# Input projection and four attention mixers of a hybrid layer merged into one block

## The edit

`mixer_stage` takes the place of the projection block and of the five mixer blocks behind it, and is one block. The projection's columns are cut into seven groups, ordered by what needs them, and TensorE works on mixer products between the groups. Products of the projection go through three banks of PSUM, and all are copied out by ScalarE. Rotary results go back over the projected columns, the stick-breaking arrays share memory with the softmax arrays, and small weights share memory with the output. ScalarE alone copies the transposes. The ten attention units come last and are the same, but the index-chosen one is first and the latent one last in each tile. The expert part takes its semaphores from the pool that was made for the long block.

```diff
--- before.py
+++ after.py
...
+IN_GROUPS = (("dsa_v", 360), ("sb_q", 512), ("dsa_q", 320), ("sb_v", 256), ("nsa_q", 384), ("cq", 416), ("k_slc", 268))
+IN_DSA_V, IN_SB_QK, IN_DSA_Q, IN_SB_V, IN_NSA_Q, IN_MLA, IN_NSA_K = range(7)
+TURN_PAIRS = ((IQ0, IQ1), (IK,), (SQ0, SQ1), (SK0, SK1), (DQ0, DQ1), (DK,), (NQ0, NQ1), (CMP,), (SLC, WIN),
+              (MQ, MQ + 1), (MQ + 2, MQ + 3), (MK, MK + 1), (MK + 2, MK + 3))
+TURN_BANKS = (3, 4, 5, 6, 7, 3, 4, 7, 1, 1, 4, 7, 6)
...
+        wuq = [y[:, 0, c * 384:(c + 1) * 384] for c in range(2)]
+        wukv = y[:, 1, 0:512]
+        mg = T[:, MQ + 4, :], T[:, MQ + 5, 0:P]
+        latT = T[:, MQ:MQ + 3, :]
...
+                def project(g):
+                    width = IN_GROUPS[g][1]
+                    wt = core.arrived(pe, g)[:, 0:DC * width].rearrange("p (c n) -> p c n", c=DC)
+                    for t in range(QT):
+                        u = QT * g + t
...
+                        for c in range(DC):
+                            mm = pe.matmul(ps[:, u % 3, 0:width], xT[:, c, t * P:(t + 1) * P], wt[:, c, :],
+                                           start=(c == 0), stop=(c == DC - 1))
...
+                        mm.then_inc(in_ready, 1)
+                def turn(i):
+                    for a, b in enumerate(TURN_PAIRS[i]):
+                        for t in range(QT):
+                            src = source(b, t)
+                            w = src.shape[1]
+                            mm = pe.transpose(ps[0:w, TURN_BANKS[i], (2 * a + t) * P:(2 * a + t + 1) * P], src, C["ident"])
+                    mm.then_inc(turned, 1)
+                def idx(i):
+                    qt, hh = divmod(i, IDX_HEADS)
+                    b, base = IQ0 + hh // 4, 32 * (hh % 4)
+                    if i >= 3:
+                        pe.wait_ge(relued, i - 2)
+                    pe.matmul(ps[:, (3, 4, 7)[i % 3], 0:S], T[base:base + 32, b, qt * P:(qt + 1) * P],
+                              T[base:base + 32, IK, :], start=True, stop=True, tile_position=(base, 0)).then_inc(scored, 1)
+                project(IN_DSA_V)
+                project(IN_SB_QK)
+                pe.wait_ge(idx_roped, 1)
+                turn(0)
+                turn(1)
+                project(IN_DSA_Q)
+                pe.wait_ge(projected, QT * (IN_SB_QK + 1))
+                turn(2)
+                turn(3)
+                pe.wait_ge(copied, 2)
+                for i in range(IDX_HEADS):
+                    idx(i)
+                project(IN_SB_V)
+                pe.wait_ge(copied, 4)
+                for hh in range(HEADS):
...
+                for i in range(IDX_HEADS, QT * IDX_HEADS):
+                    idx(i)
+                project(IN_NSA_Q)
+                pe.wait_ge(dsa_roped, 1)
+                pe.wait_ge(relued, QT * IDX_HEADS)
+                turn(4)
+                turn(5)
+                project(IN_MLA)
+                pe.wait_ge(scaled, HEADS)
+                for hh in range(HEADS):
+                    pe.wait_ge(soft, 2 * hh + 2)
+                    if hh >= 2:
+                        pe.wait_ge(bounded, hh - 1)
...
+                pe.wait_ge(nsa_q_roped, 1)
+                turn(6)
+                pe.wait_ge(copied, 5)
+                turn(7)
+                pe.wait_ge(copied, 6)
+                pe.wait_ge(cmp_loaded, 112)
+                pe.transpose(ps[:, 3, 0:CMP_LEN], pos_rows[:, :], C["ident"][0:CMP_LEN, 0:CMP_LEN]).then_inc(pos_turned, 1)
+                project(IN_NSA_K)
+                pe.wait_ge(in_ready, QT * n_in)
+                pe.sem_inc(core.used, 1)
+                pe.wait_ge(weighed, 2 * HEADS)
+                pe.wait_ge(bounded, HEADS)
+                for hh in range(HEADS):
+                    for qt in range(QT):
...
+                mm.then_inc(sb_done, 1)
+                pe.wait_ge(windows, 1)
+                for t in range(QT):
+                    pe.wait_ge(lat_normed, 2 * t + 2)
+                    if t:
+                        pe.wait_ge(projected, QT * n_in - 1)
+                    for c in range(3):
+                        mm = pe.transpose(ps[:, (3, 0)[t], c * P:(c + 1) * P], h[:, t, c * P:(c + 1) * P], C["ident"])
+                    mm.then_inc(lat_turned, 1)
+                pe.wait_ge(copied, 8)
+                for i in range(2):
+                    for j in range(CMP_LEN):
+                        mm = pe.matmul(ps[0:HD, (4, 7)[i], 0:N_CMP], cw1[i * HD:(i + 1) * HD, j, :],
+                                       zp[i * HD:(i + 1) * HD, j, :], start=(j == 0), stop=(j == CMP_LEN - 1))
+                mm.then_inc(hidden, 1)
+                pe.wait_ge(mla_loaded, 80)
+                pe.wait_ge(projected, QT * n_in - 2)
+                for t in range(QT):
+                    pe.wait_ge(lat_ready, t + 1)
+                    if t:
+                        pe.wait_ge(sb_copied, 1)
+                    for c in range(2):
+                        pe.matmul(ps[:, (3, 0)[t], 0:384], latT[:, c, t * P:(t + 1) * P], wuq[c], start=(c == 0), stop=(c == 1))
+                    pe.matmul(ps[:, (2, 5)[t], :], latT[:, 2, t * P:(t + 1) * P], wukv, start=True, stop=True).then_inc(up_ready, 1)
+                pe.wait_ge(nsa_k_roped, 1)
+                pe.wait_ge(projected, QT * n_in)
+                turn(8)
+                pe.wait_ge(gelued, 2)
+                pe.matmul(ps[:, 4, 0:N_CMP], cw2[:, 0:P], hid[:, 0, 0:N_CMP], start=True, stop=True)
+                pe.matmul(ps[0:N_CMP, 7, 0:HD], hid[:, 1, 0:N_CMP], cw2[:, P:P + HD], start=True, stop=True).then_inc(comped, 1)
+                pe.wait_ge(m_ready, 1)
+                pe.wait_ge(copied, 9)
+                turn(9)
+                pe.wait_ge(cmp_kept, 2)
+                turn(10)
+                turn(11)
+                pe.wait_ge(sb_copied, QT)
+                turn(12)
...
             @block.scalar
             def _(act):
+                def keep_columns(g):
+                    c0, width = COL[IN_GROUPS[g][0]], IN_GROUPS[g][1]
+                    for t in range(QT):
+                        u = QT * g + t
+                        act.wait_ge(in_ready, u + 1)
+                        act.activation(h[:, t, c0:c0 + width], ps[:, u % 3, 0:width], ACT.Copy).then_inc(projected, 1)
...
+                keep_columns(IN_DSA_V)
+                keep_columns(IN_SB_QK)
+                keep_turned(0)
+                keep_turned(1)
+                keep_columns(IN_DSA_Q)
+                keep_turned(2)
+                keep_turned(3)
+                for i in range(IDX_HEADS):
+                    relu(i)
+                keep_columns(IN_SB_V)
+                for hh in range(HEADS):
+                    act.wait_ge(sb_scored, hh + 1)
...
+                for i in range(IDX_HEADS, QT * IDX_HEADS):
+                    relu(i)
+                keep_columns(IN_NSA_Q)
+                for hh in range(HEADS):
+                    act.wait_ge(magnitude, hh + 1)
+                    act.activation(e[:, hh, :], e[:, hh, :], ACT.Exp, scale=-1.0).then_inc(sb_exped, 1)
+                for hh in range(HEADS):
+                    act.wait_ge(sb_exped, hh + 1)
+                    act.activation(e[:, hh, :], e[:, hh, :], ACT.Ln, bias=1.0).then_inc(logged, 1)
+                keep_turned(4)
+                keep_turned(5)
+                keep_columns(IN_MLA)
+                act.wait_ge(projected, QT * (IN_MLA + 1))
+                act.wait_ge(mla_loaded, 80)
+                for t in range(QT):
+                    for c0, w, k in ((0, 256, 0), (256, 128, 1)):
+                        act.activation(M[:, t, c0:c0 + w], h[:, t, c0:c0 + w], ACT.Square,
+                                       accum_out=mla_st[:, 2 * t + k:2 * t + k + 1]).then_inc(squared, 1)
+                keep_turned(6)
+                keep_turned(7)
+                act.wait_ge(meaned, 1)
+                act.activation(mla_st[:, 4:8], mla_st[:, 4:8], ACT.Sqrt).then_inc(rooted, 1)
+                for hh in range(HEADS):
+                    act.wait_ge(bounded, hh + 1)
+                    act.activation(e[:, hh, :], sp_[:, hh, :], ACT.Exp).then_inc(sb_weights, 1)
+                keep_columns(IN_NSA_K)
+                for t in range(QT):
+                    act.wait_ge(lat_turned, t + 1)
+                    act.activation(latT[:, :, t * P:(t + 1) * P],
+                                   ps[:, (3, 0)[t], 0:384].rearrange("p (c n) -> p c n", c=3), ACT.Copy).then_inc(lat_ready, 1)
+                act.wait_ge(hidden, 1)
+                for i in range(2):
+                    act.activation(hid[:, i, 0:N_CMP], ps[0:HD, (4, 7)[i], 0:N_CMP], ACT.Gelu_apprx_tanh).then_inc(gelued, 1)
+                keep_turned(8)
+                act.wait_ge(comped, 1)
+                act.activation(kcT[:, :], ps[:, 4, 0:N_CMP], ACT.Copy).then_inc(cmp_kept, 1)
+                act.activation(vc[:, :], ps[0:N_CMP, 7, 0:HD], ACT.Copy).then_inc(cmp_kept, 1)
+                act.wait_ge(projected, QT * n_in)
```

(173 more changed lines are left out.)

432 lines of the change are left out of this document (83 added, 349 removed).

## The computation

```
def hybrid_mixer(x, w_in, mla_q_norm, ...):
    h = split_columns(x @ w_in)
    y_a = mla_mixer(h['mla_cq'], h['mla_ckv'], h['mla_krope'], ...)   # latents up-projected, then attention
    y_b = nsa_mixer(h['nsa_q'], h['nsa_k_cmp'], ...)                  # compressed, selected and window keys, gated
    y_c = dsa_mixer(h['dsa_q'], ..., h['idx_q'], ...)                 # attention to the keys that an index chose
    y_d = stick_breaking_mixer(h['sb_q'], h['sb_k'], h['sb_v'])
    y = jnp.concatenate([y_a, y_b, y_c, y_d], axis=-1).reshape(B, S, N_GROUPS, D_GROUP)
    y = rms_norm(y, group_norm_g.reshape(N_GROUPS, D_GROUP)).reshape(B, S, D_MIX)
    return y @ w_out

# dsa_mixer, the routing: 64 keys kept for each query, of 8 index heads
    rel = jax.nn.relu(jnp.einsum('bqhd,bsd->bqhs', qi, k_idx))
    score = jnp.einsum('bqh,bqhs->bqs', wi, rel)
    score = jnp.where(k_pos[None, None, :] <= q_pos[None, :, None], score, NEG_INF)
    _, idx = lax.top_k(score, n_top)

# stick_breaking_mixer
    z = jnp.einsum('bqhd,bkhd->bhqk', qb, k) * scale
    log_1m = jnp.where(mask, jax.nn.log_sigmoid(-z), 0.0)
    after = lax.cumsum(log_1m, axis=3, reverse=True) - log_1m
    a = jnp.where(mask, jnp.exp(jax.nn.log_sigmoid(z) + after), 0.0)
    return jnp.einsum('bhqk,bkhd->bqhd', a, v)
```

## Where the time went without the edit

| | before |
|---|---|
| time, median of 3 runs (range) | 3366.96 us (3363.22 to 3371.71) |
| time of the profiled execution | 3360.43 us |
| its span | 3358.6 us |
| TensorE matmuls busy | 2268.9 us, 68% |
| VectorE busy | 1352.3 us, 40% |
| ScalarE busy | 458.0 us, 14% |
| granted TensorE clock, mean | 0.815 |
| first hybrid layer: projection | from 275.58 to 346.9 us |
| its mixers, up to the group norm | from 346.9 to 489.1 us |

### One profiled run, no edit

One profiled execution on the slowest core, in us unless ns is written; L12 is line 12 of the kernel. 1 busy time (PEld: TensorE's weight loads), 2 busy tenths in 40 slices (PEclk: granted clock), 3 DMA queues, 4 the chain that ended last, 5 costly groups with the idle time before them and its releaser, 6 DMA issues. The chain is left out here.

```text
span 3358.6 us, 28391 instructions
## 1 busy us (share of the span) xinstructions
PE 2268.9 (68%) x10555; PEld 1443.4 (43%) x10555; DVE 1352.3 (40%) x3227; ACT 458.0 (14%) x1237; POOL 1101.9 (33%) x1060
## 2 busy tenths in 40 slices
PE   6998578998998668996787237438277424750055
PEld 6853366856853465864587214112024102330011
DVE  0001551001001551004658953666715876088800
ACT  0000150000000140002227210010110102110000
POOL 0000000000000000000005775677765767668775
PEclk9998669998998669997898679759589767885567
DMA  6433203434433203433346999999999999998998
GB/s 215 150 138 124 74 14 118 150 139 153 157 139 123 74 7 125 150 138 102 126 139 271 409 407 409 405 348 409 409 409 409 384 410 409 409 409 316 395 409 346
DMA packets 319801, 833.66 MB, mean 248 GB/s; under 512 B 32729, under 2 KB 127633, under 8 KB 319664
## 3 DMA queue, kind: packets, MB, share of 16 engines
q0 software_dynamic: 152064, 553.72, 41.9%
q1 hardware_dynamic: 167600, 278.13, 24.1%
HBM read 830.12 MB, written 1.05 MB: 247 GB/s over the span
## 5 line engine op out<-in xcount | busy, mean ns | idle before, releaser
L1747 POOL DMA_INDIRECT arena<-in_f_u,arena x528 | 594.9, 1127 | 1982.6 <-POOLq L163 1790.5
L1899 DVE CUSTOM_DVE_ANT_0 arena<-arena 128x1024 f32<-128x1024 f32 x528 | 637.3, 1225 | 108.6 <-DMA arena<-in_f_u,arena 95.8
L272 PE MATMUL ps<-xT,arena 128*128 128x256 f32 x2816 | 615.4, 382 | 17.3 <-DMA arena<-in_ffn_w 13.8
L1754 POOL DMA_INDIRECT arena<-in_f_v,arena x528 | 506.8, 960 | 250.6 <-issue 139.9
L272 PEld LDWEIGHTS ps<-xT,arena 128*128 128x128 f32 x2816 | 539.5, 192 | 93.1 <-DMA arena<-in_ffn_w 14.2
L2310 PE MATMUL ps<-arena 128*32 128x512 f32 x2048 | 334.5, 782 | 226.0 <-DMA arena<-in_f_v,arena 225.5
L283 PE MATMUL ps<-arena 128*128 128x512 f32 x704 | 302.8, 592 | 0.0
L302 DVE TENSOR_TENSOR arena<-arena,ps 128x256 f32<-128x256 f32 x88 | 37.0, 421 | 620.7 <-ACT arena L296 620.7
L2310 PEld LDWEIGHTS ps<-arena 128*32 128x32 f32 x2048 | 73.2, 126 | 428.1 <-issue 426.8
L425 PE MATMUL ps<-arena,xT 128*128 128x512 f32 (+2 forms) x512 | 227.8, 607 | 11.6 <-PEq L163 11.6
L2289 PE MATMUL ps<-const_ident,arena 128*128 128x128 f32 x4 | 1.8, 448 | 327.8 <-DVE arena L1909 327.8
(11 more groups left out here) (324 smaller groups left out, 2178.3 us busy)
## 6 DMA issues: line engine op xcount, KB each, us to landing
arena<-in_ffn_w SPq DMA_DIRECT2D x92, 1024.0 KB, 7.7
arena<-in_ffn_w SPq DMA_DIRECT2D x20, 2048.0 KB, 7.8
arena<-in_f_wq SPq DMA_DIRECT2D x48, 512.0 KB, 8.1
arena<-in_a_pw_w SPq DMA_DIRECT2D x10, 2048.0 KB, 8.1
arena<-in_w_in SPq DMA_DIRECT2D x8, 2048.0 KB, 7.8
arena<-in_w_kv SPq DMA_DIRECT2D x32, 512.0 KB, 8.1
arena<-in_f_u,arena POOLq DMA_INDIRECT x528, 8.0
arena<-in_f_v,arena POOLq DMA_INDIRECT x528, 17.8
```

What stands on the lines that cost most here:

```text
L272: mm = nc.tensor.matmul(ps[:, 4 + f % 4, j * S:(j + 1) * S], w[:, c, f % 2 * P:f % 2 * P + P], xT[:, c, 0:S], start=(c == 0), stop=(c == D ...
L1747: pool.indirect_dma_start(m.rows[:, slot, :], None, u_table, at).then_inc(rows_full[slot], 16)
L1754: pool.indirect_dma_start(m.rows[:, slot, :], None, v_table, at).then_inc(rows_full[slot], 16)
L1899: dve.tensor_tensor_reduce(m.rows[:, slot, :], m.rows[:, slot, :], m.xn[:, job.tile, :], 1.0, 0.0, ALU.mult, ALU.add, m.acts[:, k:k + 1]). ...
```

## Measured

Run time went down by 2.6%.

| | before | after |
|---|---|---|
| time, median (range) | 3365.16 us (3363.22 to 3371.71) | 3277.31 us (3270.33 to 3284.31) |
| ratio, 95% interval | | 0.9736 (0.9715 to 0.9756) |
| profiled execution, its span | 3360.43 us, 3358.6 us | 3271.41 us, 3269.6 us |
| first hybrid layer, projection's first product to last mixer output | 213.6 us | 168.3 us |
| second hybrid layer, the same | 213.6 us | 168.2 us |

The account below looks back on a forecast made before the run. Hybrid layers were taken as chains that no engine fills; groups 68 to 70, products 12, stalls 14, work behind 32, attention 49 us gave 178 against 213.6 us; 31 us saved per layer, 62 for two, gave 3305 us, range 3281 to 3337.

Parts of the forecast that it names:

- the size of a layer's saving: Per hybrid layer, 35 to 40 us saved by the sum, taken as 31 us; for two layers 62 us.
- this reaches the end: Behind the hybrid layers the rest of the kernel begins earlier and is unchanged, so the saving shows in the whole time.
- The sum of a layer: New hybrid layer, projection through attention: 178 us, with a warmer clock perhaps 172, against 213.6 us.
- the seven column groups: In the projection, the seven groups still cost 68 to 70 us of TensorE.
- products and stalls between groups: Between column groups, about 12 us of transposes, index and stick-breaking products, and about 14 us of stalls.
- behind the last group, up to attention: About 32 us: stick-breaking output, compression products (13 us), latent up-projection, last rotary and transposes.
- attention: At the layer's end, attention stays a tail of 49 us.
- the slow side of the forecast: In the projection, stalls between groups drop the granted clock to 0.50; time 3440 us; chance of slower 0.05.
- the feared case: All of the projection at clock 0.50: 67 us more per layer, a loss of about 36 us per layer.
- The margin: Per layer, the saving of 35 to 40 us was taken as 31 us for semaphore steps not seen.
- the 172 us that it allowed for a warmer clock: New hybrid layer: perhaps 172 us in place of 178 us if the clock is warmer.
- no engine filled the chains of the old kernel: Old hybrid layers: projection 70 us, then 161.5 us to the output projection with VectorE busy 92 us, TensorE 101 us.

## Review

### Why the prediction had the direction and mechanism right and fell short of the size

**The main cause.** The kernel took 3277.3 us where 3305 us, with a range of 3281 to 3337 us, was forecast. It is 88 us faster because index scores, choices of keys, rotary work and stick-breaking now run on VectorE and ScalarE while TensorE multiplies the projection's column groups, in both layers. With everything in one block but all groups first, the kernel took 3328 us and a layer 200.9 and 197.6 us; interleaved, a layer takes 168.3 and 168.2 us. So about two thirds of the 45.3 us per layer are interleaving. Another 8.8 us are small weights, as far as the old kernel shows it: loaded during its projection, they made each layer 204.8 us in place of 213.6 us. The remaining 4 to 7 us per layer stay open.

**The step that failed: the size of a layer's saving.** It was put at 31 us and measured at 45.3 us. Of the 14.3 us between them, 8.7 us are terms of the sum that gave the layer's new length, above all the stalls between the groups and the work behind the last one. The other 5.6 us are a margin that was taken off the sum.

**The forecast that this reaches the end: right.** The layers lost 90.7 us and the profiled span 89.0 us. Everything behind them only began sooner.

**The sum of a layer, from a walk through the orders of the engines: 177 us against 168.3 us measured.** The prediction writes 178 us, but its terms add up to 175 to 177 us. The four terms:

| term | forecast | measured |
|---|---|---|
| the seven column groups | 70 us | 75.0 us |
| products and stalls between groups | 26 us | 19.6 us |
| behind the last group, up to attention | 32 us | 26.6 us |
| attention | 49 us | 47.1 us |

The groups of the first layer are these, in the kernel after:

```profile
L626 PE MATMUL ps<-arena,xT 128*128 128x512 f32 x32 | 13.9, 592 | 0.0
L626 PE MATMUL ps<-arena,xT 128*128 128x384 f32 x32 | 12.8, 567 | 0.0
L626 PE MATMUL ps<-arena,xT 128*128 128x360 f32 x32 | 11.9, 539 | 1.2 <-PEq L175 1.2
L626 PE MATMUL ps<-arena,xT 128*128 128x416 f32 x32 | 11.3, 512 | 0.0
...
L626 PE MATMUL ps<-arena,xT 128*128 128x256 f32 x32 | 8.8, 444 | 0.0
L626 PE MATMUL ps<-arena,xT 128*128 128x320 f32 x32 | 8.8, 432 | 0.0
...
L626 PE MATMUL ps<-arena,xT 128*128 128x268 f32 x32 | 7.5, 392 | 0.0
```

They sum to 75.0 us, and 94.6 us from first to last product leaves 19.6 us for all else, forecast as 12 us of products and 14 us of stalls. Idle time is recorded for 4.1 us of it: 3.1 us ahead of index products, 0.6 and 0.4 us in stick-breaking, and nothing for the exponentials. Busy time holds more waiting. These are the index products of the two rounds, TensorE's timeline of the kernel after:

```profile
312.77 0.71 PE L645 MATMUL ps<-arena 32*128 32x256 f32 x6
313.94 0.97 PE L645 MATMUL ps<-arena 32*128 32x256 f32 x4 [0.46 <-ACT arena L807]
316.99 1.77 PE L645 MATMUL ps<-arena 32*128 32x256 f32 x6 [2.08 <-ACT arena L807]
...
330.17 0.71 PE L645 MATMUL ps<-arena 32*128 32x256 f32 x6
331.33 3.31 PE L645 MATMUL ps<-arena 32*128 32x256 f32 x10 [0.46 <-ACT arena L807]
```

The rounds last 6.0 and 4.5 us. Six records in a row without a wait take 0.71 us, so that all 32 would take about 3.8 us, and about 6.7 us of the 10.5 us are waiting (an estimate from these rows), where about 10 us were forecast. In the first round VectorE was still at rotary work until 315.8 us; its accumulation of eight takes 4.2 us. With the 1.0 us of stick-breaking the stalls are about 8 us in place of 14 us, and the products about 12 us, as forecast. So it is the stalls that were too large: a round lets TensorE go on once its last product is issued, before VectorE has accumulated it, and the 4 us for the exponentials were covered by a column group. The clock did fall a little, as the slow side of the forecast feared: the group of 384 columns ran at a mean clock of 0.82 and took 12.8 us, more than the 11.3 us of the wider group of 416 at 1.00. All groups together cost 5 us more than forecast, not the 67 us of the feared case (by the rows 64 us: 70 us at 0.96 would be 134 us at 0.50).

Of the 32 us behind the last group, the compression products were taken from the row of the kernel before, 13.4 us for 128 records in a stretch at a clock of 0.50. Behind a stretch at 0.92 they took 9.6 us. That is most of the 5.4 us by which this term was too high.

**The margin: no row supported it.** The sum gave a saving of 35 to 40 us per layer (213.6 - 172 is nearer to 42), and it was cut to 31 us for semaphore steps that might have been overlooked. That is 5.6 us per layer (213.6 - 177 = 36.6, minus 31). With the 8.7 us of the terms and two layers it makes the 28 us between forecast and measurement. Without a margin the sum would have put the time near 3294 us (3367 - 2 x 36.6), and the 172 us that it allowed for a warmer clock near 3284 us.

**That no engine filled the chains of the old kernel, both choices of keys among them: wrong in part.** Across blocks nothing overlapped, but inside the block of the index scores something did. With one round of eight maxima in place of eight rounds in each choice of keys, the old kernel's attention began only 7.2 us sooner, not 13.9 us, because the first choice already ran beside the 13.4 us of compression products. The layers got only 4.5 and 0.5 us shorter, as what followed took longer. In the changed kernel the same cut shortened no layer: the cut time came back as 7.7 and 7.0 us more idle time of VectorE.

**The clock as the cause: mostly not.** With filler products on TensorE in the idle places of the block that projects first, the clock of the stretch between projection and attention rose from 0.61 to 0.81 and the stretch shortened by 5.1 and 4.3 us, against 29 to 33 us for interleaving. All of that came behind the stick-breaking output; the 50 us ahead of it did not get shorter. By the Trainium skill, TensorE: Matmul & The Clock Gate, section "What's actually happening", a gate sets the clock by how busy TensorE has recently been. The two stretches agree with that.

### What to carry to other kernels

When one engine is full in one stage and two others in the next, and only part of the work depends on all of it, order the first stage's products by who needs them and put the chains of the second beside them: here that took 29 to 33 us off each layer, of which 24 to 26 us were nearly all waiting that products covered. Price such a change by walking the engines' orders with durations at the clock of the new neighbourhood, from rows at either clock (the compression products took 13.4 us at 0.50 and 9.6 us at 0.74), and add no margin of one sign without a row that gives it. Before calling an engine's work exposed, look for what runs beside it: a cut of it may only turn into waiting.

### What the runs showed of the hardware that was not expected

Filler products in four idle places did not hold the clock up throughout. Behind the projection its mean was 0.81 with them, not 1.00, and in the second layer the 4.3 us gained ahead of attention were followed by an attention that took 4 us longer.

ScalarE loads a table between the exponential and the logarithm of the stick-breaking, in the kernel after:

```profile
347.95 1.28 ACT L827 ACT_TABLE_LOAD   x1
349.25 1.76 ACT L827 ACTIVATE arena<-arena 128x384 f32<-128x384 f32 x4
351.03 1.28 ACT L830 ACT_TABLE_LOAD   x1
352.32 1.76 ACT L830 ACTIVATE arena<-arena 128x384 f32<-128x384 f32 x4
```

The Trainium skill, ScalarE: Activation LUTs, section "Table sets: the hidden batching unit", lists one set that holds both functions, counts one load for a logarithm followed by an exponential, and puts a load at about 2.7 us. Here the exponential comes first, and this trace has a load ahead of each of the two, of 1.28 us; from the end of the exponentials at 351.01 us to the start of the logarithms at 352.32 us only 1.3 us pass. The loads here lie in the 8.6 us in which VectorE waits for the logarithm, and TensorE does not wait.
